# Attention outputs made with the values stationary in two column groups, copied by ScalarE and turned back

## The chip, the cores and the metric

One core of one Trainium2 chip runs the kernel. The metric is the device time of one execution in microseconds (us). Times were measured three times; the profile is one execution of its own, with the time of every instruction.

## The reference

Two transformer-like blocks run one after another on a sequence of 256 tokens of width 1024, in float32. The first block holds a gated delta rule (4 heads of 128), a sparse attention (8 heads of 64 in 2 groups that share keys and values) and a feed-forward layer; the second a Fourier mixer and a mixture of 32 experts. The change touches only the sparse attention of the first block. With 256 tokens all 4 blocks of 64 keys are among the 16 to select and the window of 512 covers everything, so both the selected and the window branch are plain causal attention, each with its own keys and values:

```
for qb in blocks of 128 queries:
    s_cmp = q @ k_cmp.T ; p_cmp = softmax(where(visible, s_cmp)) ; o_cmp = p_cmp @ v_cmp
    p_sel = softmax(where(key <= query, q @ k_slc.T)) ;            o_sel = p_sel @ v_slc
    p_win = softmax(where(key <= query, q @ k_win.T)) ;            o_win = p_win @ v_win
    out   = gate0 * o_cmp + gate1 * o_sel + gate2 * o_win
```

## The kernel before

Each engine has its own stream of instructions, written out by hand; streams meet in semaphores (`wait_ge` and `then_inc`), and an engine that waits holds up everything behind it in its stream. The attention is cut in steps `attention_step(t)`, and each engine calls the steps, at places chosen by hand, between the pieces of the delta rule that runs beside it: its triangular inverse in six levels (t 0 to 11), its four chunks (t 12 to 19), and then the merge gates and the branch products (t 20 to 25).

Steps 0 to 7 make the compressed branch (its result starts `o_nsa`). From step 8 on there are eight jobs, q = 0 to 7: for each of two query blocks b, two kinds (selected, window) and two halves, four heads each (two of each group). A job of b = 0 has 128 keys a head, one of b = 1 has 256. It goes:

- TensorE `job_scores(q)` (L1042): scores of the four heads into banks 4 and 5.
- VectorE `job_maxima(q)` (L2300 to L2305): copies the scores with the causal mask added to SBUF and takes the maxima.
- ScalarE `job_exp(q)` (L1760): exponentials of four heads with their sums.
- TensorE `job_turn(q)` (L1046, transposes of L796): turns the probabilities, four 128x128 tiles into bank 6, for b = 1 four more into bank 7. ScalarE copies them to `probsT` (L1750).
- TensorE `job_output(q)` (L1064): for each head and key block, `probsT` (128 keys x 128 queries) stands still and the 64 columns of values move, to banks 6 and 7, with queries on the partitions.
- VectorE `job_out(q)` (L2314 to L2321): reciprocal of the sums times gate, the output times that, added to `o_nsa`.

The even step 10 + 2q holds `job_turn(q)` on TensorE and on ScalarE the copies to `probsT` followed by `job_exp(q + 1)`. The odd step 11 + 2q holds `job_output(q)` and `job_scores(q + 2)` on TensorE and `job_out(q)` and `job_maxima(q + 2)` on VectorE; ScalarE has nothing there.

What stands around the late steps, in each stream's order:

- TensorE: after step 19 a wait for ScalarE's copy of the delta outputs (L1785); then steps 20 to 23, each followed by a piece of the gate projection (`last_gate`, L826: 1, 4, 1 and 2 of its 8 steps); transposes of the normed delta output (L1144); step 24; four branch products (`branch_product`, L1149); step 25; a wait for ScalarE's second copy of bank 0 (`branch_copied`); two more branch products; transposes of `o_nsa`; the last branch product; the projection of the attention branch (L1156).
- ScalarE: step 18, step 19, copy L1785, square L1787, step 20, root of the delta norms (L1662: a table load and a square root, after a wait for VectorE's mean), steps 21 to 23, copy L1793, step 24, first copy of bank 0 (L1798), step 25, a sigmoid in place (L1804, with a table load), a sigmoid out of PSUM (L1806), second and third copy of bank 0 (L1798).
- VectorE: step 19, step 20, product and reduction for the mean (L2376 to L2379), step 21, reciprocal and scaling (L2382, L2383), steps 22 to 24, sums for the branch products, L2404, step 25, L2408, L2410, L2412.

SyncE issues all DMAs, in a fixed order, each after a wait for the use of its ring slot or tile; expert weights (`w_exp`, 6 MB each) fill the ring from about 530 us on.

Of the kernel before, what the change touches and what calls it, by code (L numbers as in the profile page):

```python
# [105 lines left out]
    "gate_scalar": [("plain_gate_ready", 1), ("gate_ready", 2 * (N_FC - 1))],  # L106
    "attn_tensor": [("pairs_made", 1), ("nq_turned", 2), ("nk_turned", 1), ("hid_made", 2), ("kv_cmp_made", 1)],
    "attn_scalar": [("nq_ready", 2), ("nk_ready", 1), ("hid_ready", 2)],
    "attn_vector": [("pairs_ready", 1), ("hid_zeroed", 1), ("hid_rep_ready", 1), ("kv_cmp_ready", 1)],
    "filter_tensor": [("filt_layer", 3), ("filt_out_made", 1), ("filter_turned", 1), ("kernF_made", 1)],  # L110
# [41 lines left out]
def two_layer_program(nc, dram, dump=None):  # L152
    with ExitStack() as ctx:
# [76 lines left out]
        hid = unit[7][:, 0:64].rearrange("p (s g n) -> p s g n", s=2, g=NSA_G)  # L230
        hid_rep = unit[7][:, 64:192].rearrange("p (g r n) -> p g r n", g=NSA_G, r=NSA_R)
        kcT = unit[7][:, 192:224].rearrange("p (g n) -> p g n", g=NSA_G)
        v_cmp = unit[7][:, 256:768].rearrange("p (h d) -> p h d", d=NSA_D)
# [558 lines left out]
        def _(pe):  # L792
# [165 lines left out]
            def attention_step(t):  # L958
# [27 lines left out]
                elif t == 2:  # L986

                    pe.wait_ge(sig("hid_ready"), since("hid_ready", 1))
                    pe.matmul(ps[:, 5, 0:2 * NSA_G * N_CMP], hid_part, cols[:, C_SUM:C_SUM + 2 * NSA_G * N_CMP], start=True, stop=True)\
                      .then_inc(sig("hid_made"), 1)  # L990
                elif t == 3:

                    pe.wait_ge(sig("nsa_const_loaded"), 48)
                    pe.wait_ge(sig("hid_ready"), since("hid_ready", 2))
                    for g in range(NSA_G):
                        pe.matmul(ps[g * NSA_D:(g + 1) * NSA_D, 4, 64:80], cmp_w2[:, 0, :], hid[:, 0, g, :], start=True, stop=True)
                    pe.wait_ge(sig("hid_rep_ready"), since("hid_rep_ready", 1))
                    pe.matmul(ps[:, 4, 128:192], hid_rep.rearrange("p g r n -> p (g r n)"), cmp_w2[:, 1, :], start=True, stop=True)\
                      .then_inc(sig("kv_cmp_made"), 1)
                elif t == 4:  # L1000

                    pe.wait_ge(sig("kv_cmp_ready"), since("kv_cmp_ready", 1))
                    for b in range(NB):
                        for r in range(NSA_R):
                            at = (b * NSA_R + r) * NSA_G * CMP_STRIDE
                            m = pe.matmul(ps[:, 5, at:at + NSA_G * CMP_STRIDE], nqT[:, r, b * P:(b + 1) * P],
                                          kcT.rearrange("p g n -> p (g n)"), start=True, stop=True)
                    m.then_inc(sig("s_cmp_made"), 1)
                elif t == 6:
                    pe.wait_ge(sig("p_cmp_ready"), 1)  # L1010
                    transposes(7, [p_cmp[:, b].rearrange("p h n -> p (h n)") for b in range(NB)], "p_cmp_turned")
                elif t == 7:

                    pe.wait_ge(sig("p_cmpT_ready"), 1)
                    for b in range(NB):
                        m = pe.matmul(ps[:, 4 + b, :], p_cmpT[:, b, :], v_cmp.rearrange("p h d -> p (h d)"), start=True, stop=True)
                    m.then_inc(sig("o_cmp_made"), 1)
                elif t in (8, 9):
                    job_scores(t - 8)
                elif t >= FIRST_TURN and (t - FIRST_TURN) % 2 == 0:  # L1020
                    job_turn((t - FIRST_TURN) // 2)
                elif t > FIRST_TURN:
                    q = (t - FIRST_TURN) // 2
                    job_output(q)
                    if q + 2 < N_JOB:
                        job_scores(q + 2)

            def job_scores(q):  # L1030

                b, kind, half = JOBS[q]
                nk = (b + 1) * P
                if q:
                    pe.wait_ge(sig("scores_out"), q)
                else:
                    pe.wait_ge(sig("o_cmp_out"), 1)
                    pe.wait_ge(sig("nk_ready"), since("nk_ready", 1))
                for rr in range(2):
                    for g in range(NSA_G):  # L1040
                        gp = slice(g * NSA_D, (g + 1) * NSA_D)
                        m = pe.matmul(ps[:, 4 + g, rr * nk:(rr + 1) * nk], nqT[gp, 2 * half + rr, b * P:(b + 1) * P],  # L1042
                                      nkT[gp, kind, 0:nk], start=True, stop=True)
                m.then_inc(sig("scores_made"), 1)

            def job_turn(q):  # L1046
# [3 lines left out]
                if q:  # L1050
                    pe.wait_ge(sig("o_job_out"), q)
                else:
                    pe.wait_ge(sig("projected_out"), 9)
                for part in range(b + 1):
                    transposes(6 + part, [probs[q % 2][:, n * P:(n + 1) * P] for n in range(4 * part, 4 * part + 4)], "probs_turned")

            def job_output(q):

                b, kind, half = JOBS[q]
                for h in range(4):  # L1060
                    if h in (0, 2):
                        pe.wait_ge(sig("probsT_ready"), turned(q, 1 + (h // 2) * b))
                    for kb in range(b + 1):
                        m = pe.matmul(ps[:, 6 + h // 2, (h % 2) * NSA_D:(h % 2 + 1) * NSA_D], probsT[:, h * (b + 1) + kb, :],  # L1064
                                      nsa[:, kb, 14 + 4 * kind + h // 2, :], start=(kb == 0), stop=(kb == b))
                m.then_inc(sig("o_job_made"), 1)

# [69 lines left out]
            for t, steps in zip(range(2 * N_LEVEL + 2 * N_CHUNK, OUTPUTS_TURNED), ((0, 1), (1, 5), (5, 6), (6, KT))):  # L1137
                attention_step(t)
                last_gate(1, 3, *steps)

            pe.wait_ge(sig("o_normed"), since("o_normed", 1))
# [31 lines left out]
            pe.wait_ge(sig("branch_copied"), since("branch_copied", 2))  # L1173
            branch_product(0, oa_sums[:, 2], branch_sums[:, 2], False)
            pe.wait_ge(sig("branch_sums_ready"), since("branch_sums_ready", 3))
            pe.wait_ge(sig("branch_summed"), since("branch_summed", 1))
# [480 lines left out]
        def _(act):  # L1657
# [64 lines left out]
            def attention_step(t):  # L1722
# [15 lines left out]
                elif t == 5:  # L1738
                    act.wait_ge(sig("s_cmp_ready"), 1)
                    act.activation(p_cmp, p_cmp, ACT.Exp, scale=float(NSA_D) ** -0.5).then_inc(sig("exp_cmp_ready"), 1)  # L1740
                elif t == 6:
                    act.wait_ge(sig("p_cmp_turned"), 1)
                    act.activation(p_cmpT.rearrange("p b t -> p (b t)"), ps[:, 7, 0:256], ACT.Copy).then_inc(sig("p_cmpT_ready"), 1)
                elif t == 9:
                    job_exp(0)
                elif t >= FIRST_TURN and (t - FIRST_TURN) % 2 == 0:
# [5 lines left out]
                    if q + 1 < N_JOB:  # L1752
                        job_exp(q + 1)

            def job_exp(q):
# [246 lines left out]
        def _(dve):  # L2002
# [234 lines left out]
            def attention_step(t):  # L2237
# [22 lines left out]
                elif t == 4:  # L2260
                    dve.wait_ge(sig("s_cmp_made"), 1)
                    made = ps[:, 5, 0:256].rearrange("p (b r g n) -> p b r g n", b=NB, r=NSA_R, g=NSA_G)
# [6 lines left out]
                elif t == 5:  # L2269
                    dve.wait_ge(sig("exp_cmp_ready"), 1)  # L2270
                    link(dve.tensor_reduce(total, p_cmp, AX_X, ALU.add))
# [6 lines left out]
                elif t == 7:  # L2278
                    dve.wait_ge(sig("o_cmp_made"), 1)
                    dve.tensor_tensor(o_nsa.rearrange("p b (h d) -> p b h d", d=NSA_D),  # L2280
# [26 lines left out]
            def job_out(q):  # L2307
# [8 lines left out]
                dve.wait_ge(sig("o_job_made"), q + 1)  # L2316
                dve.tensor_tensor(o_part, ps[:, 6:8, 0:P].rearrange("p g (r d) -> p g r d", d=NSA_D), spread(by_group, 3, NSA_D), ALU.mult)\
                   .then_inc(sig("o_job_out"), 1)
# [85 lines left out]
            dve.tensor_tensor(half_of(0, 0), b_one, ps[:, 1, :], ALU.add).then_inc(sig("branch_summed"), 1)  # L2404
            attention_step(OUTPUTS_TURNED + 1)
            dve.wait_ge(sig("branch_copied"), since("branch_copied", 2))
            dve.wait_ge(sig("branch_product"), 4)
            dve.tensor_tensor(b_two, b_two, ps[:, 2, :], ALU.add).then_inc(sig("branch_summed"), 1)  # L2408
            dve.wait_ge(sig("branch_copied"), since("branch_copied", 3))
            dve.tensor_tensor(half_of(1, 1), b_three, ps[:, 2, :], ALU.add).then_inc(sig("branch_summed"), 1)  # L2410
# [716 lines left out]
```

## Time and profile before

| | us |
|---|---|
| median of 3 runs | 1052.81 |
| lowest, highest | 1052.32, 1053.44 |
| span of the profiled execution | 1050.5 |
| time of the profiled execution | not given beside its span |
| TensorE busy (matmuls) | 923.8 |
| VectorE busy | 510.8 |
| ScalarE busy | 238.6 |

The span runs from the first to the last instruction of the profiled execution, so it leaves out what lies around the kernel. PE is TensorE's matmuls, PEld its weight loads, DVE VectorE, ACT ScalarE, SPq the DMA queue of SyncE. A line number is that of the kernel before. Float32 matmuls appear as two records each.

### The profile page before, as it was taken

How to read it: one execution, taken by the hardware profiler on the slowest of the kernel's cores; microseconds unless marked ns; L12 is line 12 of the kernel's file. 1: busy time of each engine (PE TensorE's matmuls, PEld its weight loads, DVE VectorE, ACT ScalarE, POOL GpSimd, SP SyncE). 2: the span in 40 equal slices, each digit the busy share in tenths (PEclk: the TensorE clock that was granted, in tenths of full speed). 3: DMA queues.
4: the chain of work that ended last, by engine and by line, in shares of the span. 5: the costliest groups of instructions: out<-in, count | busy, mean ns of one | idle time of the engine just before them, and what ended most of it. 6: DMA issues, size and time to landing. Idle time of an engine off the chain costs nothing. (4 is left out here: it accounts for less than half of the span.)

```text
span 1050.5 us, 19577 instructions
## 1 busy us (share of the span) xinstructions
PE 923.8 (88%) x8288; PEld 618.3 (59%) x8288; DVE 510.8 (49%) x1283; ACT 238.6 (23%) x498; POOL 4.7 (0%) x11
## 2 busy tenths in 40 slices
PE   9999999999999999999999987976767776677686
PEld 7986467764499999644696445543334433343343
DVE  4894546578785555568568474321222212221122
ACT  2015223462221111000311232312121121221213
POOL 0100000000000000000000000000000000000000
PEclk9999999999999999999999999988888888888889
DMA  9744420035244444753165879999999999999995
GB/s 370 295 175 162 160 83 2 1 153 206 109 169 161 161 170 179 297 195 111 49 265 235 350 304 402 424 434 430 428 427 434 435 428 429 427 432 435 429 426 223
DMA packets 22839, 289.03 MB, mean 275 GB/s; under 512 B 2688, under 2 KB 4480, under 8 KB 8192
## 3 DMA queue, kind: packets, MB, share of 16 engines
q1 hardware_dynamic: 22784, 288.23, 67.1%
q8 instruction: 43, 0.70, 0.3%
q14 instruction: 12, 0.10, 0.0%
HBM read 287.17 MB, written 1.05 MB: 274 GB/s over the span
## 5 line engine op out<-in xcount | busy, mean ns | idle before, releaser
L463 PE MATMUL ps<-sb_ring,sb_own 128*32 128x256 f32 x1936 | 154.1, 480 | 104.8 <-DMA sb_ring<-w_exp 101.3
L463 PEld LDWEIGHTS ps<-sb_ring,sb_own 128*32 128x32 f32 x1936 | 80.1, 137 | 176.7 <-issue 108.0
L2898 DVE TENSOR_TENSOR sb_own<-sb_own,ps 128x128 f32<-128x128 f32 x32 | 9.2, 288 | 310.6 <-ACT sb_own L1950 310.6
L1281 PE MATMUL ps<-sb_nsa,sb_ring 128*128 128x128 f32 x640 | 74.7, 275 | 0.0
L1281 PEld LDWEIGHTS ps<-sb_nsa,sb_ring 128*128 128x128 f32 x640 | 73.1, 192 | 0.0
L483 PE MATMUL ps<-sb_ring,sb_own 128*32 128x256 f32 (+1 forms) x1024 | 60.4, 375 | 4.1 <-DVE sb_own L2898 2.7
L1961 ACT ACTIVATE sb_own<-ps 128x256 f32<-128x256 f32 x32 | 12.3, 385 | 208.5 <-PE ps L463 208.5
L1281 PE MATMUL ps<-sb_hT,sb_ring 128*128 128x128 f32 x480 | 56.9, 275 | 0.0
L1281 PEld LDWEIGHTS ps<-sb_hT,sb_ring 128*128 128x128 f32 x480 | 55.3, 192 | 0.1
L814 PE MATMUL ps<-sb_ring,sb_hT 128*128 128x512 f32 (+1 forms) x128 | 50.6, 550 | 0.0
L483 PEld LDWEIGHTS ps<-sb_ring,sb_own 128*32 128x32 f32 x1024 | 30.7, 109 | 30.0 <-issue 10.7
L1319 PE MATMUL ps<-sb_ring,sb_raw 128*128 128x512 f32 x86 | 42.0, 592 | 0.0
L1957 ACT ACT_TABLE_LOAD x31 | 39.8, 1283 | 0.6
L814 PEld LDWEIGHTS ps<-sb_ring,sb_hT 128*128 128x128 f32 x128 | 23.8, 190 | 24.1 <-issue 22.4
L498 PE MATMUL ps<-sb_own 32*128 32x256 f32 (+1 forms) x528 | 36.7, 393 | 0.0
L446 PE MATMUL ps<-sb_merge,sb_own 128*32 128x256 f32 x512 | 34.4, 379 | 0.8 <-DVE sb_own L511 0.5
L1968 ACT ACTIVATE sb_own<-ps 128x256 f32<-128x256 f32 x31 | 11.9, 384 | 99.3 <-PE ps L483 96.2
L1860 ACT ACTIVATE sb_raw<-ps 128x256 f32<-128x256 f32 x30 | 11.5, 385 | 87.5 <-PE ps L1281 87.5
L1319 PEld LDWEIGHTS ps<-sb_ring,sb_raw 128*128 128x128 f32 x86 | 16.3, 190 | 20.6 <-issue 20.6
L452 PE MATMUL ps<-sb_cols,sb_own 128*128 128x128 f32 x128 | 27.1, 294 | 0.7 <-ACT sb_own L1961 0.5
L498 PEld LDWEIGHTS ps<-sb_own 32*128 32x128 f32 x528 | 23.4, 184 | 6.1 <-issue 5.4
L452 PEld LDWEIGHTS ps<-sb_cols,sb_own 128*128 128x128 f32 x128 | 12.8, 140 | 20.4 <-issue 11.8
(605 smaller groups left out, 1504.3 us busy)
## 6 DMA issues: line engine op xcount, KB each, us to landing
sb_ring<-w_exp SPq DMA_DIRECT2D x26, 4096.0 KB, 23.5
sb_ring<-w_exp SPq DMA_DIRECT2D x38, 2048.0 KB, 22.6
sb_ring<-w_in SPq DMA_DIRECT2D x13, 2048.0 KB, 8.4
sb_ring<-w_gu SPq DMA_DIRECT2D x11, 2048.0 KB, 8.0
sb_ring<-w_dn SPq DMA_DIRECT2D x10, 1024.0 KB, 6.9
sb_ring<-w_out SPq DMA_DIRECT2D x4, 2048.0 KB, 7.8
sb_ring<-w_branch SPq DMA_DIRECT2D x2, 2048.0 KB, 8.7
sb_ring<-cmp_w SPq DMA_DIRECT2D x1, 2048.0 KB, 8.3
```

The source lines that it names most:

```text
L446: m = pe.matmul(ps[group(j), 0, 0:256], pick[par][:, b, :], xn[:, b, j * 256:(j + 1) * 256], start=(b == 0), stop=(b == NB - 1))
L452: m = pe.transpose(ps[:, bank, c * P:(c + 1) * P], part[:, c * P:(c + 1) * P], ident)
L463: m = pe.matmul(ps[group(j), 2, 0:256], hgT[:, k, :], w[j // 2][k][:, (j % 2) * 256:(j % 2 + 1) * 256], start=(k == 0), stop=(k == KT - 1))
L483: m = pe.matmul(out[group(q), pieces, :], actT[:, f, :], w[:, pieces, f, q, :], start=(f == 0), stop=(f == 3))
L498: m = pe.matmul(acc[:, q, b, at], pickT[par][group(q), b, :], down_part[group(q), at], start=False, stop=stop, skip_group_check=True)
L814: m = pe.matmul(ps[:, (n + 2) % 4, 0:width], hT[:, k, b * P:(b + 1) * P], w[:, k, 0:width], start=(k == 0), stop=(k == KT - 1))
L1281: m = pe.matmul(out[:, i, :], w[:, k, i * P:(i + 1) * P], h[:, k, :], start=start and i == 0 and k == 0, stop=(k == KT // 2 - 1), skip_gro ...
L1319: m = pe.matmul(ps[:, SUM_BANK[j], :], *terms[j], start=(n == 0), stop=(n == N_FC - 1), skip_group_check=True)
L1860: act.activation(gu_part_of(n, j), made_half(n, 0), ACT.Copy).then_inc(sig("main_out"), 1)
L1957: act.activation(stat[:, 15:16], cols[:, C_EPS:C_EPS + 1], ACT.Silu)
L1961: act.activation(gu_part, ps[:, 2, 0:256], ACT.Copy).then_inc(sig("gu_part_ready"), 1)
L1968: act.activation(down_part, ps[:, 1, Q_COLS:2 * Q_COLS], ACT.Copy).then_inc(sig("down_out"), 1)
```

## The change

`job_output` swaps its operands: the values of one group (128 keys x 64) stand still in one half of the array's columns, the other group's in the other half, and `probsT` of the group's two heads moves, 256 columns. The result, in bank 6 alone, has head dimensions on the partitions. ScalarE copies it to `o_jobT` in SBUF in the odd step. A new `job_back(q)` on TensorE waits for that copy and turns it back by two transposes, into bank 7, from where VectorE scales it as before. `job_back(q)` stands after `job_scores(q + 2)` in the odd step; for job 6 after the last piece of the gate projection, for job 7 after the fifth branch product. `job_turn(q)` now waits for the copy in place of VectorE's read, and before its second bank for VectorE's read. On VectorE step 25 goes behind L2408. The other hunks put nine semaphores of steps 4 to 7 into shared ones (`since(name, 1)` is then their count) and make no instruction.

```diff
+        o_jobT = unit[7][:, 768:1024]
@@ tensor, attention_step, odd steps
                     job_output(q)
                     if q + 2 < N_JOB:
                         job_scores(q + 2)
+                        job_back(q)
@@ tensor, job_turn
                 if q:
-                    pe.wait_ge(sig("o_job_out"), q)
+                    pe.wait_ge(sig("o_jobT_ready"), q)
                 else:
                     pe.wait_ge(sig("projected_out"), 9)
                 for part in range(b + 1):
+                    if q and part:
+                        pe.wait_ge(sig("o_job_out"), q)
                     transposes(6 + part, [probs[q % 2][:, n * P:(n + 1) * P] for n in range(4 * part, 4 * part + 4)], "probs_turned")
@@ tensor, job_output
-                for h in range(4):
-                    if h in (0, 2):
-                        pe.wait_ge(sig("probsT_ready"), turned(q, 1 + (h // 2) * b))
-                    for kb in range(b + 1):
-                        m = pe.matmul(ps[:, 6 + h // 2, (h % 2) * NSA_D:(h % 2 + 1) * NSA_D], probsT[:, h * (b + 1) + kb, :],
-                                      nsa[:, kb, 14 + 4 * kind + h // 2, :], start=(kb == 0), stop=(kb == b))
-                m.then_inc(sig("o_job_made"), 1)
+                pe.wait_ge(sig("probsT_ready"), turned(q, b + 1))
+                for kb in range(b + 1):
+                    for g in range(NSA_G):
+                        at = 2 * g * (b + 1) + kb
+                        m = pe.matmul(ps[g * NSA_D:(g + 1) * NSA_D, 6, 0:2 * P].rearrange("p (r t) -> p r t", t=P),
+                                      nsa[:, kb, 14 + 4 * kind + g, :], probsT[:, at:at + b + 2:b + 1, :], start=(kb == 0), stop=(kb == b))
+                m.then_inc(sig("o_jobT_made"), 1)
+
+            def job_back(q):
+
+                pe.wait_ge(sig("o_jobT_ready"), q + 1)
+                if q:
+                    pe.wait_ge(sig("o_job_out"), q)
+                transposes(7, [o_jobT[:, r * P:(r + 1) * P] for r in range(2)], "o_job_made")
@@ tensor, after the last piece of the gate projection
+            job_back(N_JOB - 2)
@@ tensor, branch products
             branch_product(0, oa_sums[:, 2], branch_sums[:, 2], False)
+            job_back(N_JOB - 1)
@@ scalar, attention_step
+                elif t > FIRST_TURN:
+                    q = (t - FIRST_TURN) // 2
+                    act.wait_ge(sig("o_jobT_made"), q + 1)
+                    act.activation(o_jobT, ps[:, 6, 0:2 * P], ACT.Copy).then_inc(sig("o_jobT_ready"), 1)
@@ vector, job_out
-                dve.tensor_tensor(o_part, ps[:, 6:8, 0:P].rearrange("p g (r d) -> p g r d", d=NSA_D), spread(by_group, 3, NSA_D), ALU.mult)\
+                dve.tensor_tensor(o_part, ps[:, 7, 0:2 * P].rearrange("p (r g d) -> p g r d", g=NSA_G, d=NSA_D), spread(by_group, 3, NSA_D), ALU.mult)\
@@ vector, branch sums
-            attention_step(OUTPUTS_TURNED + 1)
             dve.wait_ge(sig("branch_copied"), since("branch_copied", 2))
             dve.wait_ge(sig("branch_product"), 4)
             dve.tensor_tensor(b_two, b_two, ps[:, 2, :], ALU.add).then_inc(sig("branch_summed"), 1)
+            attention_step(OUTPUTS_TURNED + 1)
```

## Rows read from the trace of the kernel before

**Rows 1.** The page, busy us, share of span, instructions.
```profile
PE 923.8 (88%) x8288; PEld 618.3 (59%) x8288; DVE 510.8 (49%) x1283; ACT 238.6 (23%) x498; POOL 4.7 (0%) x11
```

**Rows 2.** Chain of waits: start us, us, what.
```profile
663.66 3.50 PE ps L463 x64
667.17 22.51 DMA sb_ring<-w_exp
```

**Rows 3.** Waits of the DMA queue, 225 to 667: total us, times, longest.
```profile
SPq L604 <- PE ps L1281: 85.1, 7, 12.2
...
SPq L659 <- PE ps L1378: 31.9, 1, 31.9
```

**Rows 4.** Windows (PE, PEld, DVE, ACT, POOL busy, clock, DMA, GB/s); TensorE's wait, 142 to 242.
```profile
212.00:227.00 15.00, 15.00 (x88) 10.55 (x86) 12.52 (x22) 9.78 (x24) 0.00 (x0) 1.00 0.08 15
227.00:242.00 15.00, 14.67 (x54) 8.03 (x53) 10.33 (x16) 6.60 (x11) 0.00 (x0) 1.00 0.86 358
...
PE ps L1149 <- ACT sb_own L1793: 0.3, 1, 0.3
```

**Rows 5.** Timeline of TensorE: start us, us, engine line op out<-in, count.
```profile
187.69 1.10 PE L1064 MATMUL ps<-sb_nsa,sb_hT 128*128 128x64 f32 x8
188.72 0.71 PE L1042 MATMUL ps<-sb_ring 64*128 64x128 f32 x8
...
213.58 1.89 PE L1064 MATMUL ps<-sb_nsa,sb_hT 128*128 128x64 f32 x16
215.41 1.13 PE L1042 MATMUL ps<-sb_ring 64*128 64x256 f32 x8
216.47 3.70 PE L826 MATMUL ps<-sb_ring,sb_hT 128*128 128x512 f32 x8
```

**Rows 6.** Timeline of TensorE, instructions of the kinds that the change adds.
```profile
142.48 1.21 PE L968 MATMUL ps<-sb_cols,sb_nsa 128*64 128x64 f32 x32
...
164.52 0.44 PE L796 MATMUL ps<-sb_cols,sb_ring 128*128 128x128 f32 x2
...
624.08 3.66 PE L463 MATMUL ps<-sb_ring,sb_own 128*32 128x256 f32 x64
```

**Rows 7.** Timeline of ScalarE around the jobs.
```profile
164.99 0.38 ACT L1743 ACTIVATE sb_ring<-ps 128x256 f32<-128x256 f32 x1
...
179.41 0.19 ACT L1760 ACTIVATION_READ_ACCUMULATOR sb_ring<-sb_ring,sb_misc 128x1 f32 x1
...
209.84 1.00 ACT L1785 ACTIVATE sb_own<-ps 128x1024 f32<-128x1024 f32 x1
...
216.86 1.28 ACT L1662 ACT_TABLE_LOAD   x1
218.16 0.21 ACT L1662 ACTIVATE sb_small<-sb_small 128x8 f32<-128x8 f32 x1
...
224.93 0.19 ACT L1760 ACTIVATION_READ_ACCUMULATOR sb_ring<-sb_ring,sb_misc 128x1 f32 x1
...
230.10 1.28 ACT L1804 ACT_TABLE_LOAD   x1
231.39 0.63 ACT L1804 ACTIVATE sb_merge<-sb_merge 128x512 f32<-128x512 f32 x1
231.93 0.58 ACT L1806 ACTIVATE sb_merge<-ps 128x512 f32<-128x512 f32 x1
232.91 0.60 ACT L1798 ACTIVATE sb_raw<-ps 128x512 f32<-128x512 f32 x1 [0.41 <-PE ps L1149]
```

**Rows 8.** Timeline of VectorE, the state update of the third chunk.
```profile
200.05 1.12 DVE L2363 SCALAR_TENSOR_TENSOR sb_ring<-sb_ring,sb_own,ps 128x128 f32<-128x128 f32 x4
```

**Rows 9.** Windows with idle TensorE and after it; PEclk is the third figure from the end.
```profile
644.90:648.30 3.40, 0.04 (x6) 0.03 (x4) 0.00 (x0) 0.24 (x2) 0.00 (x0) 1.00 0.88 371
...
680.30:689.80 9.50, 0.00 (x0) 0.01 (x1) 0.20 (x2) 1.87 (x3) 0.00 (x0) 0.71 1.02 442
690.00:700.00 10.00, 9.99 (x130) 5.53 (x129) 2.41 (x11) 1.05 (x3) 0.00 (x0) 0.78 0.99 423
```

More of the change, by code:

```diff
@@ L106 @@
     "gate_scalar": [("plain_gate_ready", 1), ("gate_ready", 2 * (N_FC - 1))],
-    "attn_tensor": [("pairs_made", 1), ("nq_turned", 2), ("nk_turned", 1), ("hid_made", 2), ("kv_cmp_made", 1)],
-    "attn_scalar": [("nq_ready", 2), ("nk_ready", 1), ("hid_ready", 2)],
-    "attn_vector": [("pairs_ready", 1), ("hid_zeroed", 1), ("hid_rep_ready", 1), ("kv_cmp_ready", 1)],
+    "attn_tensor": [("pairs_made", 1), ("nq_turned", 2), ("nk_turned", 1), ("hid_made", 2), ("kv_cmp_made", 1), ("s_cmp_made", 1), ("p_cmp_turned", 1), ("o_cmp_made", 1)],
+    "attn_scalar": [("nq_ready", 2), ("nk_ready", 1), ("hid_ready", 2), ("exp_cmp_ready", 1), ("p_cmpT_ready", 1)],
+    "attn_vector": [("pairs_ready", 1), ("hid_zeroed", 1), ("hid_rep_ready", 1), ("kv_cmp_ready", 1), ("s_cmp_ready", 1), ("p_cmp_ready", 1), ("o_cmp_out", 1)],
     "filter_tensor": [("filt_layer", 3), ("filt_out_made", 1), ("filter_turned", 1), ("kernF_made", 1)],
@@ L1009, in attention_step @@
                 elif t == 6:
-                    pe.wait_ge(sig("p_cmp_ready"), 1)
+                    pe.wait_ge(sig("p_cmp_ready"), since("p_cmp_ready", 1))
                     transposes(7, [p_cmp[:, b].rearrange("p h n -> p (h n)") for b in range(NB)], "p_cmp_turned")
                 elif t == 7:
-                    pe.wait_ge(sig("p_cmpT_ready"), 1)
+                    pe.wait_ge(sig("p_cmpT_ready"), since("p_cmpT_ready", 1))
                     for b in range(NB):
@@ L1036, in job_scores @@
                 else:
-                    pe.wait_ge(sig("o_cmp_out"), 1)
+                    pe.wait_ge(sig("o_cmp_out"), since("o_cmp_out", 1))
                     pe.wait_ge(sig("nk_ready"), since("nk_ready", 1))
@@ L1738, in attention_step @@
                 elif t == 5:
-                    act.wait_ge(sig("s_cmp_ready"), 1)
+                    act.wait_ge(sig("s_cmp_ready"), since("s_cmp_ready", 1))
                     act.activation(p_cmp, p_cmp, ACT.Exp, scale=float(NSA_D) ** -0.5).then_inc(sig("exp_cmp_ready"), 1)
                 elif t == 6:
-                    act.wait_ge(sig("p_cmp_turned"), 1)
+                    act.wait_ge(sig("p_cmp_turned"), since("p_cmp_turned", 1))
                     act.activation(p_cmpT.rearrange("p b t -> p (b t)"), ps[:, 7, 0:256], ACT.Copy).then_inc(sig("p_cmpT_ready"), 1)
@@ L2260, in attention_step @@
                 elif t == 4:
-                    dve.wait_ge(sig("s_cmp_made"), 1)
+                    dve.wait_ge(sig("s_cmp_made"), since("s_cmp_made", 1))
                     made = ps[:, 5, 0:256].rearrange("p (b r g n) -> p b r g n", b=NB, r=NSA_R, g=NSA_G)
@@ L2269, in attention_step @@
                 elif t == 5:
-                    dve.wait_ge(sig("exp_cmp_ready"), 1)
+                    dve.wait_ge(sig("exp_cmp_ready"), since("exp_cmp_ready", 1))
                     link(dve.tensor_reduce(total, p_cmp, AX_X, ALU.add))
@@ L2278, in attention_step @@
                 elif t == 7:
-                    dve.wait_ge(sig("o_cmp_made"), 1)
+                    dve.wait_ge(sig("o_cmp_made"), since("o_cmp_made", 1))
                     dve.tensor_tensor(o_nsa.rearrange("p b (h d) -> p b h d", d=NSA_D),
```

## The prediction, made before the change was run

> **What bounds the kernel now.** I read the page first, for the busy shares [rows 1]: TensorE works 88% of the span of 1050.5 us. That average hides two regimes, so I went to the chain of waits next [rows 2]: up to 667 us it is made of TensorE and VectorE work, and from there of transfers of expert weights, one after another to the end. The waits of the DMA queue show who starts the transfers before that [rows 3]: between 225 and 667 us every wait of over 10 us ends with a TensorE instruction; the two largest groups stand there, seven waits of 85.1 us together and one of 31.9 us. The late part is thus bound by DMA, but its clock is started by TensorE, and a microsecond lost by TensorE at 230 us is a microsecond at the end. The change sits in the attention jobs, 178 to 240 us. There the table by windows shows TensorE busy 15.00 of 15 us and 14.67 of 15 [rows 4], at full clock, ScalarE 9.78 and 6.60, VectorE 12.52 and 10.33; TensorE's own waits in this stretch are short, and only 0.3 us of them is on ScalarE. So TensorE's instruction order is the path, the other two have slack, and the question is whether the new waits on ScalarE fit into it.
>
> No separate time of the profiled execution is given; I work on its span of 1050.5 us, which is 2.3 us under the median of 1052.81 us, and carry the difference over.
>
> **TensorE work, taken away and added.** Before, a job of the first row block spends 188.72 - 187.69 = 1.03 us in its output matmuls, one of the second 215.41 - 213.58 = 1.83 us [rows 5]. After, values stand still and 256 probability columns move, in two column groups: 4 records for a first-block job, 8 for a second-block one (a f32 matmul is two records). A close row is the expert line with 256 columns in four column groups: 64 records in 3.66 us, 0.057 each [rows 6]. Two groups instead of four make that 0.11 each, so 0.46 and 0.9 us. That two groups do run beside each other is seen at 142.48 us, 32 records of 64 columns in 1.21 us [rows 6], 0.038 a record. With something for filling I take 0.5 and 0.95. The ends are 0.25 (four groups' pace) and, with no overlap of the groups, 0.9 and 1.8 us. The two transposes back are new: 2 of them at 164.52 us took 0.44 us with their tail [rows 6], of which I count 0.4. Sum: 4 x (0.5 + 0.4 - 1.03) + 4 x (0.95 + 0.4 - 1.8) = -0.5 - 1.8 = -2.3 us. This is the gain if nobody waits.
>
> The Trainium skill has a rule against this change: TensorEngine Tiling (Array Packing), Key Properties, says that changing the tiling mode drains the engine. Each job gains one change into 128x64 tiles and one back to full width for the transposes. In the trace a burst of 32 half-width records followed by full-width transposes took 1.21 us in all [rows 6], hardly more than its records, so I take no further term; were the rule to cost another 0.1 us a change, as an estimate, the 16 changes would turn the 2.3 us into 0.7.
>
> **The new waits.** Each job now goes TensorE -> ScalarE copy -> TensorE transposes -> VectorE. The copy of 256 columns from PSUM is 0.38 us, as the first of [rows 7] shows; if ScalarE is free, it hides behind the scores of job q+2, which last 1.06 us in the second block (216.47 - 215.41) [rows 5]. But ScalarE works in the order written, and there the copy of job q stands behind the exponentials of job q+1 and whatever else comes first. job_back is a blocking wait in TensorE's queue, and everything behind it (gate projections, the turn of the next job) waits too. Step by step, with before's clock:
>
> Job 0: ScalarE is in the exponentials of job 1 until 179.41 + 0.19 = 179.60 [rows 7]. TensorE, now done with outputs and scores at 179.6, waits for the copy until 180.1: 0.5 us. It is then 0.5 + 0.4 - 0.53 = 0.4 us late.
>
> Jobs 1 to 3: ScalarE is idle when the copy is due, and each job saves 0.1 us. VectorE gets its data later by the transposes: its state update of the third chunk ended at 200.05 + 1.12 = 201.17 [rows 8], 0.6 us before TensorE wanted it, and it moves back by about 0.9 with the job's output ahead of it. That costs about 0.3. TensorE comes to job 4 0.4 - 0.4 + 0.3 = 0.3 us late, less 0.1 that it waited for VectorE before job 2's turn and no longer does: 0.2.
>
> Job 4: the exponentials of job 5 came just before the copy of the delta outputs (L1785) at 209.84 [rows 7]. They depend on the maxima, which VectorE computes after the output of job 3 that it now gets 0.8 us later, so they end near 210.9. The new copy of 0.38 and L1785 of 1.0 us follow, and TensorE waits for L1785 before it turns job 5: 212.3 in place of 211.8. Running total +0.5 us.
>
> Job 5: here ScalarE has, in this order, the exponentials of job 6, the table load (216.86, 1.28 us) and square root (218.16, 0.21 us), and only then the copy. The root waits for a mean which VectorE computes after the maxima; all this is 0.8 late. The root ends near 219.2 and the copy near 219.5. TensorE has finished outputs and scores of job 7 at 216.5 and stands before the transposes until 219.6: 3.1 us of idle, with the gate projection (at 216.47 before) [rows 5] locked behind them. It resumes after the transposes at 220.0: total +3.5.
>
> Job 6: probabilities of job 7 end on ScalarE at 224.93 + 0.19 = 225.1 before [rows 7], and 3.4 us later now, at 228.5; copy, then transposes at 228.95. TensorE would be there at 228.0. Wait 1.0, transposes 0.4, outputs 0.8 saved: total +4.1.
>
> Job 7: at the end of its outputs the 0.8 saved leaves +3.3, i.e. 239.4. ScalarE's order is: copy of job 7, table load, two sigmoids, and then the copy of a bank of TensorE for which the next branch product waits. Before, the load and the sigmoids (230.10 to 232.5) lay under the branch products, and the bank's copy was done at 232.91 + 0.60 = 233.5 [rows 7], before the outputs of job 7 even began. Now they all follow the outputs: 0.38 + 1.28 + 0.60 + 0.55 + 0.60 and 0.15 of hand-overs = 3.55 us in which TensorE stands. Total +6.8. The transposes of job 7 come after that product, copied long before: +0.4, so +7.2. VectorE's moved step finishes the attention output while TensorE is in its next product of 1.7 us, no further wait.
>
> Downstream of 240 us nothing has its own date: all are gated by TensorE's order [rows 3]. 1050.5 + 7.2 = 1057.7 us of span, 1052.8 + 7.2 = **1060.0 us**.
>
> **Rivals.** (a) The change is faster, because the copy finds ScalarE free: then only the sum of work counts, -2.3 us, 1050.5 us. For it: ScalarE is busy only 9.78 of 15 and 6.60 of 15 us [rows 4]. Against: its order is fixed, and the load, root and sigmoids stand between. It is decided at one place, job 5: if ScalarE's copy starts within 1 us of TensorE's last output matmul, this rival wins. Chance 0.06.
> (b) The late part takes the loss in, being at DMA pace after 667 us [rows 2]: the time stays within 2 us of before. Against it, that stage's transfers start at TensorE's word [rows 3]. Chance 0.04.
> (c) The two stops of over 3 us cost the clock as well. For it: TensorE was idle from 680.3 to 689.8 us, and over the ten us from 690 the clock averaged 0.78 of 2.4 GHz, which is 4.4 us at 1.2 GHz [rows 9]; against it: across the 3.40 us from 644.90, with TensorE idle, it stayed at 1.00 [rows 9]. The chance is real, as my stops are of just that size. Full-width work loses half of 4.4 us, some 2.3 with the edges: 1062.3 with one fall, 1064.6 with two. The Trainium skill, TensorE: Matmul & The Clock Gate, Part 1, says that the engine falls to half speed when idle and gets it back by sustained work; the first row does not bear this out for a stop of 3.4 us, the second does for a longer one. Chance 0.15.
> (d) The two column groups do not overlap with 256 columns: outputs take 0.9 and 1.8 us. In jobs 0, 4, 5 and 6 much of this vanishes in the waits; jobs 1, 2, 3 and 7 pay 0.4 + 0.4 + 0.4 + 0.85 = 2.1 us: 1062.1. Chance 0.10.
> The forecast has 0.65.
>
> **Numbers.** Under the forecast, the terms of 3.1, 1.0 and 3.55 us are each good to 0.5 us, so 1058 to 1062. Adding (c) with one fall and (d) upwards, and part-hidden waits downwards, the range is 1056.5 to 1063.5. About 0.2% (2 us) is what a measurement can tell from no change: faster 0.06, same 0.05, slower 0.89.
>
> **What would show it.** In the trace after: TensorE's idle before the transposes of line job_back, put down to ScalarE, one of about 3 us near 217 us, one of 1 us near 228, and an idle of 3.5 us before a branch product near 240 us with the table load and two sigmoids after the last output copy. Output matmuls at 0.5 and 0.95 us a job. The first expert transfers of the chain start about 7 us later. I am wrong if the idle of TensorE in the stretch is under 4 us, if the output matmuls take their old time, or if the stretch ends late by 7 us and the span does not.

## The result and the profile after

The changed kernel took 1059.92 us (median of 4 runs, 1058.35 to 1061.18) against 1052.57 us of the kernel before (median of 4 runs, 1050.14 to 1053.44). The ratio on record is 1.0078, interval 1.0062 to 1.0095; the two medians alone give 1.0070, inside the interval. The forecast was 1060.0 us, 7.2 us slower; the medians are 7.35 us apart. The profiled execution had a span of 1058.9 us and a time of 1061.18 us. Line numbers below are those of the changed kernel: L797 are the transposes, L1068 the new output matmuls, L1044 the scores, L827 the gate projection, L1161 the branch products, L1770 the new copy of ScalarE, L1802 and L1815 its copies that were L1785 and L1798.

The page has TensorE 4.5 us busier, with 32 matmul records fewer [rows 1]:

```profile
PE 928.3 (88%) x8256; PEld 615.9 (58%) x8256; DVE 510.9 (48%) x1283; ACT 240.8 (23%) x506; POOL 4.7 (0%) x11
```

Among TensorE's waits from 142 to 252 us are four that the kernel before did not have; of waits on ScalarE it had only the one of 0.3 us in [rows 4] (total us, times, longest):

```profile
PE ps L797 <- ACT sb_ring L1770: 3.8, 3, 3.1
PE ps L1161 <- ACT sb_raw L1815: 3.5, 1, 3.5
PE ps L797 <- ACT sb_own L1802: 0.5, 1, 0.5
...
PE ps L1144 <- DVE sb_ring L2380: 0.4, 1, 0.4
```

Its timeline shows where they lie; it is to be read beside [rows 5]:

```profile
178.97 0.65 PE L1068 MATMUL ps<-sb_hT,sb_nsa 128*64 128x256 f32 x4
179.56 0.71 PE L1044 MATMUL ps<-sb_ring 64*128 64x128 f32 x8
180.45 0.44 PE L797 MATMUL ps<-sb_cols,sb_ring 128*128 128x128 f32 x2 [0.18 <-ACT sb_ring L1770]
...
212.10 1.09 PE L797 MATMUL ps<-sb_cols,sb_ring 128*128 128x128 f32 x8 [0.47 <-ACT sb_own L1802]
...
214.16 1.08 PE L1068 MATMUL ps<-sb_hT,sb_nsa 128*64 128x256 f32 x8
215.18 1.13 PE L1044 MATMUL ps<-sb_ring 64*128 64x256 f32 x8
219.37 0.69 PE L797 MATMUL ps<-sb_cols,sb_ring 128*128 128x128 f32 x2 [3.06 <-ACT sb_ring L1770]
219.85 4.88 PE L827 MATMUL ps<-sb_ring,sb_hT 128*128 128x512 f32 x8
...
230.00 0.44 PE L797 MATMUL ps<-sb_cols,sb_ring 128*128 128x128 f32 x2 [0.60 <-ACT sb_ring L1770]
...
239.55 1.08 PE L1068 MATMUL ps<-sb_hT,sb_nsa 128*64 128x256 f32 x8
244.12 3.75 PE L1161 MATMUL ps<-sb_ring,sb_raw 128*128 128x512 f32 x4 [3.49 <-ACT sb_raw L1815]
247.67 0.63 PE L797 MATMUL ps<-sb_cols,sb_ring 128*128 128x128 f32 x2
248.10 2.70 PE L1161 MATMUL ps<-sb_ring,sb_own 128*128 128x512 f32 x4
```

Two things are to be seen. The outputs themselves are cheap: 1.02 us from start to start (214.16 to 215.18) where they took 1.83 [rows 5]. And before two instructions TensorE stands for 3.06 and 3.49 us. ScalarE's timeline over those two places, to be read beside [rows 7], says why:

```profile
217.54 1.28 ACT L1675 ACT_TABLE_LOAD   x1
218.84 0.21 ACT L1675 ACTIVATE sb_small<-sb_small 128x8 f32<-128x8 f32 x1
218.95 0.36 ACT L1770 ACTIVATE sb_ring<-ps 128x256 f32<-128x256 f32 x1
...
240.69 0.38 ACT L1770 ACTIVATE sb_ring<-ps 128x256 f32<-128x256 f32 x1 [5.58 <-PE ps L1068]
241.09 1.28 ACT L1821 ACT_TABLE_LOAD   x1
242.38 0.63 ACT L1821 ACTIVATE sb_merge<-sb_merge 128x512 f32<-128x512 f32 x1
242.92 0.58 ACT L1823 ACTIVATE sb_merge<-ps 128x512 f32<-128x512 f32 x1
243.39 0.59 ACT L1815 ACTIVATE sb_raw<-ps 128x512 f32<-128x512 f32 x1
```

At job 5 the copy comes last, behind the root's table load; at job 7 it comes first and holds back a table load and two sigmoids that used to be done under the branch products.

A third thing is in the lengths: eight records of the gate projection take 4.88 us, which took 3.70 [rows 5], and four of the branch product 3.75, which took 1.94 before:

```profile
236.16 1.94 PE L1149 MATMUL ps<-sb_ring,sb_raw 128*128 128x512 f32 x4
```

The windows of the changed kernel give the reason; the figure before the last two is the granted clock:

```profile
212.00:216.00 4.00, 3.79 (x26) 2.30 (x26) 3.86 (x7) 2.63 (x7) 0.00 (x0) 1.00 0.00 0
...
219.30:221.00 1.70, 1.63 (x4) 1.12 (x5) 0.80 (x2) 0.02 (x1) 0.00 (x0) 0.50 0.00 0
221.00:223.00 2.00, 2.00 (x4) 0.73 (x4) 1.93 (x4) 0.00 (x0) 0.00 (x0) 0.64 0.00 0
...
244.00:246.00 2.00, 1.88 (x3) 0.87 (x4) 0.94 (x3) 0.00 (x0) 0.00 (x0) 0.50 0.25 98
246.00:248.00 2.00, 2.00 (x5) 0.86 (x4) 0.00 (x0) 0.09 (x1) 0.00 (x0) 0.50 0.00 0
248.00:250.00 2.00, 2.00 (x5) 0.96 (x4) 1.45 (x3) 0.51 (x1) 0.00 (x0) 0.57 0.00 0
250.00:252.00 2.00, 2.00 (x12) 1.27 (x11) 1.17 (x2) 0.73 (x2) 0.00 (x0) 1.00 0.00 0
```

Behind each long stop TensorE runs at a granted clock of 0.50, which is 1.2 GHz, for some microseconds. To compare kernels whatever the start of an execution was like, I take as the stretch the time from the first output matmul of job 0 to the first load of feed-forward weights, which waits for the last branch product. Before, 242.44 - 178.44 = 64.00 us; in the changed kernel 253.42 - 178.97 = 74.45 us (two lines of before, then one of the changed kernel):

```profile
178.44 1.10 PE L1064 MATMUL ps<-sb_nsa,sb_hT 128*128 128x64 f32 x8
242.44 0.33 SPq L604 DMA_DIRECT2D sb_ring<-w_gu  x1
...
253.42 0.33 SPq L605 DMA_DIRECT2D sb_ring<-w_gu  x1
```

So the stretch is 10.45 us longer, more than the 8.4 us between the two spans. The start of the execution gave 0.5 more (178.97 against 178.44), the part behind the stretch 2.6 less: 808.06 us from that load to the end before (1050.5 - 242.44), 805.48 us after.

### The profile page after: what moved, and what is told of

Its sections match the earlier page's. It is cut to its first block and busy times, and to the rows that moved or that the text cites. A ratio compares the mean times of both kernels' runs of the same rounds, so it can differ in the third digit from the quotient of the medians.

```text
span 1058.9 us, 19528 instructions
## 1 busy us (share of the span) xinstructions
PE 928.3 (88%) x8256; PEld 615.9 (58%) x8256; DVE 510.9 (48%) x1283; ACT 240.8 (23%) x506; POOL 4.7 (0%) x11
```

## The experiments

Theory: ScalarE's order makes the stops, and the stops cost the clock as well. Rival: the loss is work and hand-overs of the longer path, wherever ScalarE's copy stands. The stretch of each run, all from profiles:

| run | stretch, us | against before | ratio of times (interval) |
|---|---|---|---|
| before | 64.00 | | |
| changed | 74.45 | +10.45 | 1.0078 (1.0062 to 1.0095) |
| e1, job 7's copy behind the sigmoids | 69.57 | +5.57 | 1.0027 (1.0016 to 1.0037) |
| e2, job 5's copy ahead of the exponentials | 68.70 | +4.70 | 1.0042 (1.0025 to 1.0058) |
| e3, both | 63.53 | -0.47 | 0.9988 (0.9979 to 0.9997) |
| e4, changed, stops filled | 70.16 | +6.16 | 1.0049 (1.0033 to 1.0066) |
| e5, e3 and job 6's transposes later | 63.37 | -0.63 | 0.9981 (0.9972 to 0.9990) |
| e6, before and eight matmuls of no use | 70.86 | +6.86 | 1.0062 (1.0049 to 1.0075) |
| e7, before and the side hunks | 63.99 | -0.01 | 0.9999 (0.9987 to 1.0011) |
| e8, changed again | 74.47 | +10.47 | 1.0079 (1.0065 to 1.0092) |
| e9, e5 and VectorE's first sum earlier | 62.51 | -1.49 | 0.9966 (0.9954 to 0.9978) |

**e1.** On ScalarE, step 25 goes behind the second copy of bank 0.

```diff
             branch_main(0)
-            attention_step(OUTPUTS_TURNED + 1)
             ...
             branch_main(1)
+            attention_step(OUTPUTS_TURNED + 1)
             branch_main(2)
```

> Theory (ScalarE's order makes the stops): with the copy of job 7 behind the sigmoids and the second copy of bank 0, the idle of 3.49 us before the branch product goes, and with it the low clock behind it (which made the next six us some 2.6 longer). TensorE's first branch product of the stretch after it comes some 6 us earlier; against the kernel before the stretch is 4 to 5 us late instead of 10.4, and the time is 1.003 to 1.005 of before. Rival (the loss is work and hand-overs of the longer path, wherever ScalarE's copy stands): the idle only moves, to the transposes of job 7, and the ratio stays at 1.006 to 1.009.

The stop is gone; the product follows the outputs at once and runs at full clock:

```profile
240.95 1.08 PE L1068 MATMUL ps<-sb_hT,sb_nsa 128*64 128x256 f32 x8
241.96 1.98 PE L1161 MATMUL ps<-sb_ring,sb_raw 128*128 128x512 f32 x4
```

Nothing moved to the transposes of job 7, where the rival had it move. The ratio of 1.0027 is just under the 1.003 to 1.005 expected. The stretch is 4.9 us shorter than the changed kernel's, not 6, and 5.57 us late where 4 to 5 were expected: the low clock behind the other stop lasted longer in this execution, and the gate projection took 6.31 us.

**e2.** On ScalarE, the copy of job 5 goes ahead of the exponentials of job 6 (and so of the root).

```diff
                            .then_inc(sig("probsT_ready"), 1)
+                    if q in (5,):
+                        job_copy(q)
                     if q + 1 < N_JOB:
                         job_exp(q + 1)
```

> Theory: with the copy of job 5 ahead of the exponentials of job 6 the idle of 3.06 us shrinks to under 0.5 and the low clock behind it (1.2 us in the gate projection) goes; the exponentials of job 6 start 0.3 later, hidden. Stretch 3.5 to 4 us shorter than in the changed kernel, time 1.004 to 1.006 of before. Rival (work and hand-overs): 1.006 to 1.009, and the exponentials that come later give the time back at the turn of job 6.

The stop of 3.06 us is gone altogether, and the projection takes 3.60 us:

```profile
216.16 0.44 PE L797 MATMUL ps<-sb_cols,sb_ring 128*128 128x128 f32 x2
216.44 3.60 PE L827 MATMUL ps<-sb_ring,sb_hT 128*128 128x512 f32 x8
```

Against the changed kernel the stretch lost 5.75 us where 3.5 to 4 were expected, again by the clock: behind the remaining stop of 3.49 us the first product took 3.62 us and the second 1.88, where the changed kernel had 3.75 and 2.70. The same stop of 3.49 us was thus followed by a shorter time at the low clock here.

**e3.** Both edits.

> Theory: both stops gone, clock at 1.00 all through the stretch. What stays is 0.2 (job 0), 0.5 (state update), 0.5 (copy of the delta outputs), 0.6 to 1.0 (job 6) of idle against some 3 us less work: stretch 0 to 1 us late, time 0.999 to 1.001 of before. Rival (work and hand-overs): still above 1.004.

The stretch came out 0.5 us shorter than before, where 0 to 1 us longer was expected, and 10.9 us shorter than in the changed kernel, by moving two instructions in one engine's queue; TensorE's instructions are the same in the same order. The rival falls. What is left of waiting is 0.8 us on the copy of L1776 (jobs 0 and 6), 0.5 on the delta outputs and 0.4 on the state update.

**e4.** The changed kernel with work of no use in the stops (its results are never read).

```diff
+                        if q == N_JOB - 3:
+                            fill(3)
                         job_back(q)
             ...
             attention_step(OUTPUTS_TURNED + 1)
+            fill(3)
             pe.wait_ge(sig("branch_sums_ready"), since("branch_sums_ready", 2))
```

> The changed kernel with three matmuls of no use (128x512, about 2.7 us) in each of the two long stops; the stops stay as long. Theory (the stops cost the clock as well): the granted clock stays at 1.00, the stretch is some 3.5 us shorter than in the changed kernel, and the time is 1.003 to 1.006 of before. Rival (the low clock behind the stops costs nothing at the end, as it is taken in later): the stretch gains but the ratio stays within 0.001 of that of the changed kernel, 1.0078.

The stops stay in place, the clock stays up. Windows over the 3.7 us behind the first and the 6 us behind the second:

```profile
218.90:222.60 3.70, 3.70 (x13) 1.74 (x12) 3.32 (x5) 0.00 (x0) 0.00 (x0) 1.00 0.00 0
241.90:247.90 6.00, 6.00 (x22) 3.27 (x23) 4.34 (x8) 1.68 (x3) 0.00 (x0) 1.00 0.07 27
```

The stretch is 4.29 us shorter than without the filling. The places of the stops themselves did not change: from the start of the scores to the transposes of job 5 it is 4.19 us in the changed kernel and 4.18 here, from the outputs of job 7 to the branch product 4.57 in both. So this is what the clock costs, and 6.16 us is what the change costs without it. At the end, 1.0049 against 1.0078 and 1.0079: the rival's 0.001 is passed, though the intervals touch.

**e5.** e3, and on TensorE `job_back` of job 6 behind the transposes of the delta output.

```diff
-            job_back(N_JOB - 2)
             ...
             m.then_inc(sig("o_turned"), 1)
+            job_back(N_JOB - 2)
```

> Both copies placed as in the run with both, and TensorE's transposes of job 6 behind those of the delta output. Theory (order alone): the idle of 0.6 us before the transposes of job 6 goes, and with it 0.6 to 1.0 us of the stretch; time 0.996 to 0.9995 of before, at or a little under the run with both copies moved. Rival (work and hand-overs of the longer path cannot be hidden): no gain on 0.9988.

The ratio is inside the expectation, but the stretch is only 0.16 us shorter than in e3, where 0.6 to 1.0 was expected; what e5 gains on e3 is not clear of noise. The idle before job 6's transposes went and an equal one appeared: VectorE now makes job 6's output before its first sum for the branch products, and TensorE waits for the sums.

```profile
230.79 3.70 PE L1160 MATMUL ps<-sb_ring,sb_raw 128*128 128x512 f32 x8 [0.60 <-DVE sb_ring L2075]
```

**e6.** The kernel before with eight matmuls of no use (bank 3, never read) behind the outputs of job 7.

> The kernel before with eight matmuls of no use (128x512, about 7 us together) behind the outputs of job 7, clock kept. Theory of the prediction (nothing behind the stretch has its own date): all 7 us arrive at the end, ratio 1.0066. Rival (the expert stage waits for transfers already before it is bound by them, and takes part of a delay in): 1 to 2 us less arrive, ratio 1.0045 to 1.0057, and the first row of the chain that is a transfer starts 7 us later, the third only some 5.5.

In the profile the stretch is 6.86 us longer and the span 4.4; over the runs the ratio of 1.0062 makes 6.5 us (5.1 to 7.9), while the two medians are only 5.05 us apart. The interval holds both answers. The first transfer row of the chain starts at 671.44, 4.3 us late, not 7, so the profile alone speaks for the rival; e7 qualifies this.

**e7.** The kernel before with the merged semaphores and VectorE's moved step only.

> The kernel before with the side hunks of the change alone: nine semaphores merged into shared ones, and VectorE's step 25 behind L2408. Theory: no effect, 0.999 to 1.001. Rival (they carry part of the loss): above 1.002.

No effect on the time or on the stretch. Its profile has 806.84 us behind the stretch, and those of e1 to e6, e8 and e9 have 805.0 to 805.4, whether their stretch is 1.5 us shorter or 10.5 us longer than before. Only the profiled execution of before stands further out, with 808.06. The give-back is thus not a matter of how late the stretch ends.

The traces show where the difference arises. In all eleven the load of expert weights below (L665, in the changed kernels L666) is issued 385.33 to 385.37 us behind the end of the stretch: up to there a delay arrives whole. The next issue of the same line comes 413.02 us behind it in the profile of before and 414.39 in that of e7, but 409.6 to 410.7 us in the other nine. In the profile of before the two are:

```profile
627.79 0.33 SPq L665 DMA_DIRECT2D sb_ring<-w_exp  x1
655.46 0.33 SPq L665 DMA_DIRECT2D sb_ring<-w_exp  x1
```

In that of e6 they are issued at 635.02 and 659.73 us, with the end of its stretch at 249.68.

In between, before and e7 have one idle of TensorE, of 3.36 and 3.09 us, before an expert product; no single idle of the other nine is over 1.64 us there. What decides whether it occurs stays open. This is the line for it in the profile of before (600 to 690 us; "issue" means that the profile shows nothing it waited for):

```profile
PE ps L463 <- issue: 3.4, 1, 3.4
```

The times agree. In this group of runs the spans of the kernel before lie at 1047.2 to 1048.7 and at 1049.9 to 1051.6 us, those of e7 at 1047.2 to 1048.0 and at 1049.3 to 1051.0. Those of e6 keep within 1.2 us, at a median 7.35 us above that of the shorter group of before and 4.75 above that of the longer: against the shorter group all of its 6.86 us arrive.

**e8.** The changed kernel unaltered.

> The changed kernel once more, unaltered, for a second profile and a closer ratio. Theory (idle fixed by ScalarE's order, 3.1 and 3.5 us again; the length of the low clock behind them differs from execution to execution, as the gate projection took 4.88 us in one profile and 6.31 in another): ratio 1.006 to 1.008, the same two idles to 0.1 us, gate projection and branch product of other lengths than 4.88 and 3.75 us. Rival (the low clock is of fixed length): 4.88 and 3.75 again.

```profile
219.14 0.69 PE L797 MATMUL ps<-sb_cols,sb_ring 128*128 128x128 f32 x2 [3.05 <-ACT sb_ring L1770]
219.62 4.90 PE L827 MATMUL ps<-sb_ring,sb_hT 128*128 128x512 f32 x8
...
243.91 3.75 PE L1161 MATMUL ps<-sb_ring,sb_raw 128*128 128x512 f32 x4 [3.49 <-ACT sb_raw L1815]
```

Stops and low clock are the same to 0.02 us, so for this pair of executions the expectation of other lengths was wrong and its rival right. A fixed length is not shown by that: e1 (6.31 us behind the first stop) and e2 (3.62 and 1.88 us behind the second) had other lengths behind the same stops. The ratio is inside the expectation. The changed kernel's own spans scatter, 1056.2 to 1058.9 us in the first four runs and 1056.8 to 1059.2 here, and both profiles are of longer executions (1058.9 and 1058.3); whether the shorter ones had less time at the low clock, no profile shows.

**e9.** e5, and VectorE's first sum (`right_sums(branch_sums, branch_block, 0)`) ahead of its step 22.

> The run with job 6's transposes later, and VectorE's first sum for the branch products ahead of the output of job 6. Theory (order alone): the idle of 0.6 us before the second pair of branch products goes, 0.6 us less, ratio 0.9965 to 0.9985. Rival: VectorE then gives job 6 later and the turn of job 7 waits as long: 0.998 as in that run.

The 0.60 us before the second pair of branch products is gone:

```profile
226.28 3.60 PE L1160 MATMUL ps<-sb_ring,sb_own 128*128 128x512 f32 x8
229.72 3.60 PE L1160 MATMUL ps<-sb_ring,sb_raw 128*128 128x512 f32 x8
```

The stretch is 0.86 us shorter than in e5, where 0.6 was expected. This version beats both kernels, by a small margin: 1048.32 us against 1052.0 us of the kernel before in the same group of runs, 0.9966. Of the 3.7 us, 1.5 are in the stretch. The rest fits the part behind it, 805.40 us here against 808.06 in the profile of before, but no profile of before is from this group, whose spans (1048.7 to 1051.5 us) show no gap between a shorter and a longer kind. All spans of e3, e5 and e9 keep within 1.5 us each.

## Why the prediction was right, point by point

**What bounds the kernel.** Right. The stretch is TensorE's order, and e3 shows the reverse as well: with TensorE's instructions and their order as in the changed kernel and the two long stops gone, the loss is gone. One reading of [rows 3] was wrong without harm: the second largest group is not the 31.9 us but a single wait of 82.5 us (L584), which also ends with a TensorE instruction.

**Work.** Output matmuls 0.59 and 1.02 us a job (forecast 0.5 and 0.95), two transposes 0.37 us at 180.45 to 180.82 (forecast 0.4). The two column groups do overlap, so rival (d) is out. No cost of changing the tiling mode shows beyond these.

**Waits.** Job 0: 0.18 us (0.5 forecast). State update 0.45 (0.3). The turn of job 5: 212.10 less the 0.53 us by which this execution began late is 211.57; before it was 211.79, and 212.3 was forecast. VectorE got the output of job 3 not 0.8 us later but 0.5 (205.11 less 0.53 against 204.08), and ScalarE's exponentials of job 5 ended near 210.35 on that clock, not 210.9. Job 5: 3.06 (3.1). Job 6: 0.60 (1.0). Job 7: 3.49 (3.55). The match at job 5 is partly luck: by the forecast's own terms (0.5 us late, 0.85 saved on the outputs) TensorE would have been done at 216.1, not 216.5, and in the trace both ends of that idle came some 0.7 us earlier than forecast, 215.78 and 218.84. The total there is set by ScalarE, so the slip does not enter the sum. With the clock kept up the change cost 6.16 us (e4) where the sum had 7.2: the turn of job 5 came 0.7 us earlier than forecast, so the terms up to there were too large by that, and the term of job 6 by 0.4.

**The clock.** Here the forecast was wrong in its weights. Rival (c) had 0.15, priced at 2.3 us a fall; it happened, twice, in both profiles of the changed kernel, and e4 puts it at 4.29 us for the two falls together, so the price was about right and the chance was not. The step that failed is the reading of [rows 9]: one idle of 3.4 us without a fall was weighed against a fall after 9.5 us, and from one execution nothing could be said of 3.1 and 3.5 us. The Trainium skill, TensorE: Matmul & The Clock Gate, Why this matters for your kernels, asks that idle gaps between bursts be kept short or the clock goes back to half; that these two stops lost it agrees; the idle of 3.36 us in before that kept it, and one of 1.61 us in e6 that lost it, do not follow from such a rule.

**Downstream.** The forecast had the whole loss arrive. Up to 385 us behind the stretch that is shown to 0.04 us in eleven profiles, and the length of the whole rest agrees within 0.5 us in nine of them. What the forecast could not know from one profile is that the spans of the kernel before fall in two groups (seen in e5's runs), and that this profile has a longer rest than the others: 808.06 us. Against that profile the changed kernel looks 2.6 us better than its stretch. The first transfer of the chain starts at 677.90 us, 10.7 us later than at [rows 2], where 7 was forecast.

So the mechanism, a blocking wait on copies that stand at the wrong place of ScalarE's order, was right. That the number came out at 1060.0 us is luck beside it, for three sizes cancel: 1.0 us too much for waits, 4.3 us of clock left out, and 2.6 us which the profile of before has behind the stretch and those of the changed kernel have not. Together they make 7.9 us, and 8.4 with the 0.5 us of the start, which is the difference of the two spans; the 7.35 us between the medians lies within the scatter of single runs around it.

## What to carry to other kernels

A copy by another engine cost little here by its length of 0.38 us and much by its place in that engine's queue: read off, for each new blocking wait, what stands ahead of the awaited instruction and what now stands behind it. Both directions counted here, 3.06 us for what was ahead and 3.49 us for what was behind. For stops of TensorE like the two here, allow for time at half clock behind them as well (4.29 us for the two), and try moving the awaited instruction before moving the wait.

## What the runs showed of the hardware

The clock fell across idles of 3.06 and 3.49 us and not across one of 3.36 us [rows 9]. The length of an idle alone does not decide, for at the same places of the expert stage other executions differ. The expert product before which the kernel before idled 3.36 us and kept its clock (33 records in 2.13 us) came after 3.09 us in e7, and there the clock behind it was 0.55 from 647.9 to 650 us and the 33 records took 3.82 us. Before another expert product TensorE idles 1.6 us in all eleven profiles. In before the clock stayed:

```profile
632.30 1.93 PE L483 MATMUL ps<-sb_ring,sb_own 128*32 128x256 f32 x32 [1.63 <-DVE sb_own L2898]
```

In e6 the same 32 records, from 639.52 us and behind 1.61 us of idle, took 3.52 us at a granted clock of 0.57 until 641 and 0.50 until 643 us.

In the changed kernel the half clock lasted until between 221 and 223 us behind the first stop and between 248 and 250 us behind the second (0.64 and 0.57 as mean clock of those two windows). The same eight gate records took 3.60 us at full clock (e2) and 4.88, 4.90 and 6.31 us behind a fall (changed kernel, e8, e1).

The Trainium skill, ScalarE: Activation LUTs, What ACT_TABLE_LOAD costs, puts a drain of about 1.4 us beside each table load; at 241.07 us the copy ended, the load ran from 241.09 to 242.37 and the sigmoid began at 242.38, so no such drain is seen here.
